# Five value buffers, squares inside the odd output run, a prologue with the scale groups first, in a two-layer decoder step

### What does this kernel compute?

```python
for l in range(DEPTH):                      # DEPTH = 2
    mod = cmod @ W['ada_w'][l] + W['ada_b'][l]
    sh1, sc1, g1, sh2, sc2, g2 = [m[:, None, :] for m in jnp.split(mod, 6, axis=-1)]
    hm = _rmsnorm(x, W['norm_mix_g'][l]) * (1.0 + sc1) + sh1
    if l % 2 == 0:
        out, (k, v, lf, cb) = _even_mixer(hm, e, fox_attend, conv_init(e), W)
    else:
        out, S = _odd_mixer(hm, o, pos, ret_init(o), ret_chunk, W)
    x = x + g1 * out
    hf = _rmsnorm(x, W['norm_ffn_g'][l]) * (1.0 + sc2) + sh2
    ff = (jax.nn.silu(hf @ W['w_ffn_gate'][l]) * (hf @ W['w_ffn_up'][l])) @ W['w_ffn_down'][l]
    x = x + g2 * ff
```

### What does the change do?

Four things, in one kernel:

- Values: units 11 and 13 go into two more buffers (the key pages' `kp` and a part of `QB`, free once all key products are made), so units 12, 14 and 15 find the old buffers free earlier. The last `ov` job moves into step 31, the jobs around it shift by a step. SP issues all key pages before value units 3 and 4.
- Odd output run: six of the eight squares of the norm that follows it are made inside the run, behind the block split two ahead, each once its tile of X is updated.
- Prologue: the groups of the scale come first, then those of the shift. The fourth group is loaded behind the first two weight blocks, and its `adr` and `ada` jobs stand halfway through the first pair of products. `modulate_first` is cut accordingly.
- Loads: the cosine and sine tables come after four weight blocks; the forget weights `wf` and the bias `bfg` are issued on ACT after the second `adr` copy, and the `conv_sample` store after the first modulation. The jobs behind them wait for them there.

```diff
+V_AT = {17: 0, 20: 1, 22: 2, 24: 3, 27: 4, 28: 5, 30: 6, 31: 7}
+GATHER_AT = {19: 0, 21: 1, 23: 2, 25: 3, 28: 4, 30: 5, 31: 6}
+LATE_SLOT = {11: 3, 12: 2, 13: 4, 14: 0, 15: 1}
+def value_slot(u):
+    return LATE_SLOT.get(u, u % 3)
+FIRST_GROUPS = (2, 3, 0, 1)
...
         def value_page(u, j):
-            return vp_c[:, j] if u % 3 == 2 else (vp_a, vp_b)[u % 3][:, j, 1]
+            s = value_slot(u)
+            return (vp_a[:, j, 1], vp_b[:, j, 1], vp_c[:, j], kp[:, j], QB[:, 2 + j])[s]
...
+            elif u in (11, 13):
+                eng.wait_ge(prod_ready, NPG)
+            elif u == 12:
+                eng.wait_ge(v_used, 5)
+            elif u == 14:
+                wait_job(eng, ("ov", 4))
+            elif u == 15:
+                eng.wait_ge(v_used, 6)
...
-            for g in range(ADA_FIRST):
+            for g in range(ADA_FIRST - 1):
                 ada_rows_early(g)
                 if g > 0:
                     ada_turn(g - 1)
-            ada_turn(ADA_FIRST - 1)
+            ada_turn(ADA_FIRST - 2)
...
                 for k in range(kt):
+                    if halfway and k == kt // 2:
+                        halfway()
                     pe.wait_ge(ready, before + k + 1)
...
-            for dst, src in rows:
+            for dst, src in rows[:N_VEC_LOADS]:
                 act.dma_start(dst, src).then_inc(rows_loaded, 16)
-            store(act, A["conv_sample"][0, :, 0:CW - 2, :], A["state_conv"][0, :, 1:CW - 1, :])
...
-            for g in range(ADA_FIRST):
+            for g in range(ADA_FIRST - 1):
                 take_rows(g)
+                if g == 1:
+                    for dst, src in rows[N_VEC_LOADS:]:
+                        act.dma_start(dst, src).then_inc(bulk_loaded, 16)
...
             modulate(0)
+            act.wait_ge(bulk_loaded, 16 * N_BULK_LOADS)
+            n.up(f(wf_hi[:], wf[:], ACT.Copy), lf_act)
+            store(act, A["conv_sample"][0, :, 0:CW - 2, :], A["state_conv"][0, :, 1:CW - 1, :])
...
                     for q in range(KD):
                         ahead(out_start(2) + q + 2)
+                        if q == 2:
+                            spare_states_left(act)
+                        if q >= 2:
+                            squares(3, q - 2, q - 1)
...
-            spare_states_left(act)
-            squares(3)
+            squares(3, KD - 2)
...
-            sp.dma_start(con[:, P:], A["consts"][:, P:]).then_inc(x_loaded, 16)
+            sp.dma_start(con[:, P:C_COS], A["consts"][:, P:C_COS]).then_inc(x_loaded, 16)
+            sp.dma_start(con[:, C_KDEC:], A["consts"][:, C_KDEC:]).then_inc(x_loaded, 16)
...
-            key_pages(4, 56)
+            key_pages(4, 64)
             values(3, 5)
-            key_pages(56, 64)
```

More of the change, by code:

```diff
@@ L93, with value_loads @@
 DN_AT = {16: 0, 26: 1}
[L95 to L99, removed]
+V_AT = {17: 0, 20: 1, 22: 2, 24: 3, 27: 4, 28: 5, 30: 6, 31: 7}
+GATHER_AT = {19: 0, 21: 1, 23: 2, 25: 3, 28: 4, 30: 5, 31: 6}
+V_LOAD_AT = {9: ((2, (0, 1)),), 10: ((2, (2, 3)),), 18: ((3, (3,)), (4, (3,))), 21: ((5, (3,)), (6, (3,))),
+             23: ((7, (3,)), (8, (3,))), 25: ((9, (3,)), (10, (3,)), (11, (3,)), (13, (3,))),
+             28: ((12, (3,)), (14, (3,))), 29: ((15, (3,)),)}
+LATE_SLOT = {11: 3, 12: 2, 13: 4, 14: 0, 15: 1}
+def value_slot(u):
+    return LATE_SLOT.get(u, u % 3)
+def value_loads(u):
+    return sum(value_slot(i) == value_slot(u) for i in range(u + 1))
 PER_STEP = 3
@@ L108, in pages_of, with group_at @@
     return range(min(PER_STEP * x, NPG), min(PER_STEP * x + PER_STEP, NPG))
+FIRST_GROUPS = (2, 3, 0, 1)
+def group_at(s):
+    return FIRST_GROUPS[s] if s < ADA_FIRST else s
 def half_slot(x):
@@ L191, in psum_jobs @@
     jobs += norm(0)
-    for g in range(ADA_FIRST):
+    for g in range(ADA_FIRST - 1):
         jobs += [(("adr", g), "A")] + ([(("ada", g - 1), "D")] if g else [])
-    jobs += [(("ada", ADA_FIRST - 1), "D")] + [(("flT", c), "A") for c in range(2)]
+    jobs += [(("ada", ADA_FIRST - 2), "D"), (("adr", ADA_FIRST - 1), "A"), (("ada", ADA_FIRST - 1), "D")]
+    jobs += [(("flT", c), "A") for c in range(2)]
     for m in range(3, N_OUT_EVEN):
@@ L240, in psum_jobs @@
                 jobs += [(("ov", V_AT[x]), "A")]
-    jobs += [(("og", NB - 2), "D"), (("ov", NB - 1), "A"), (("og", NB - 1), "D")]
+    jobs += [(("og", NB - 1), "D")]
     for g in range(ADA_EVEN, ADA_LATE, 2):
@@ L557, in build @@
         x_loaded, rows_loaded, pages_loaded = sem("x_loaded"), sem("rows_loaded"), sem("pages_loaded")
+        bulk_loaded, trig_loaded = sem("bulk_loaded"), sem("trig_loaded")
         raw_loaded = [sem(f"raw_loaded{i}") for i in range(4)]
         k_page = [sem(f"k_page{i}") for i in range(4)]
-        v_unit = [sem(f"v_unit{i}") for i in range(3)]
+        v_unit = [sem(f"v_unit{i}") for i in range(5)]
         early_loaded = [sem(f"early_loaded{i}") for i in range(4)]
@@ L635, in value_unit @@
             for j in js:
-                page(eng, 4 * u + j, cache_v, value_page(u, j), v_unit[u % 3])
+                page(eng, 4 * u + j, cache_v, value_page(u, j), v_unit[value_slot(u)])
         def wait_job(eng, name):
@@ L662, in build @@
             ra, rd = ra + a, rd + d
-        N_ROW_LOADS, G_FFN = 13, (5, 47)
+        N_VEC_LOADS, N_BULK_LOADS, G_FFN = 11, 2, (5, 47)
         X_BEFORE = (0, 8, 32, 56, 80)
@@ L775, in _ @@
             bank = open_job("xs")
-            pe.wait_ge(x_loaded, 64)
+            pe.wait_ge(x_loaded, 80)
             for k in range(KD):
@@ L785, in _ @@
             bank = open_job("vec")
-            pe.wait_ge(rows_loaded, 16 * N_ROW_LOADS)
+            pe.wait_ge(rows_loaded, 16 * N_VEC_LOADS)
             turn(bank[:, 0:V_ROWS], rows_v[:], V_ROWS)
@@ L837, in _, with last_early_group @@
                     ada_turn(g - 1)
-            ada_turn(ADA_FIRST - 1)
+            ada_turn(ADA_FIRST - 2)
+            def last_early_group():
+                ada_rows_early(ADA_FIRST - 1)
+                ada_turn(ADA_FIRST - 1)
             def product(j, slot, kt, hi, lo, first=0):
@@ L848, in product, with first_pair @@
                 return mm
-            def first_pair(ready, before, n0, kt, hi, lo, base_a, base_d):
+            def first_pair(ready, before, n0, kt, hi, lo, base_a, base_d, halfway=None):
                 for k in range(kt):
+                    if halfway and k == kt // 2:
+                        halfway()
                     pe.wait_ge(ready, before + k + 1)
@@ L978, in _ @@
             base = runs["in_even"][0]
-            first_pair(h_ready, 0, N_IN_EVEN, KD, H_hi, H_lo, base, 0)
+            first_pair(h_ready, 0, N_IN_EVEN, KD, H_hi, H_lo, base, 0, last_early_group)
             forget_gates()
@@ L1095, in past_values @@
                 for u in (2 * b, 2 * b + 1):
-                    pe.wait_ge(v_unit[u % 3], 64 * (u // 3 + 1))
+                    pe.wait_ge(v_unit[value_slot(u)], 64 * value_loads(u))
                     for j in range(4):
@@ L1127, in _ @@
             wait_emptied(pe, "cumT")
+            pe.wait_ge(trig_loaded, 16)
             pe.wait_ge(rows_clear, 4)
@@ L1177, in _ @@
                         conv_out(CONV_OUT_AT[x])
-            gather(NB - 2)
-            past_values(NB - 1)
             gather(NB - 1)
@@ L1406, in _ @@
                     (bfg[:], A["b_forget"].broadcast_to((P, HEADS)))]
-            assert len(rows) == N_ROW_LOADS
-            for dst, src in rows:
+            assert len(rows) == N_VEC_LOADS + N_BULK_LOADS
+            for dst, src in rows[:N_VEC_LOADS]:
                 act.dma_start(dst, src).then_inc(rows_loaded, 16)
-            store(act, A["conv_sample"][0, :, 0:CW - 2, :], A["state_conv"][0, :, 1:CW - 1, :])
-            act.wait_ge(x_loaded, 64)
+            act.wait_ge(x_loaded, 80)
             n.up(f(cn_silu[:], cn[:], ACT.Silu), c_silu)
@@ L1437, in modulate @@
                 for k in range(KD):
+                    if i == 0 and k == KD // 2:
+                        take_rows(ADA_FIRST - 1)
                     act.wait_ge(scaled_ready, KD * i + k + 1)
@@ L1474, in _ @@
             squares(0)
-            act.wait_ge(rows_loaded, 16 * N_ROW_LOADS)
-            n.up(f(wf_hi[:], wf[:], ACT.Copy), lf_act)
-            for g in range(ADA_FIRST):
+            for g in range(ADA_FIRST - 1):
                 take_rows(g)
+                if g == 1:
+                    for dst, src in rows[N_VEC_LOADS:]:
+                        act.dma_start(dst, src).then_inc(bulk_loaded, 16)
             for i in range(2):
@@ L1664, in _ @@
                         value_unit(act, u, js)
-            value_unit(act, 2 * NB - 1, (3,))
-            past_values(NB - 1)
             def gates(layer):
@@ L1943, in ada_mod @@
             def ada_mod(g):
-                n.up(v.tensor_tensor(mod[:, 4 * g:4 * g + 4, :],
+                t0 = 4 * group_at(g)
+                n.up(v.tensor_tensor(mod[:, t0:t0 + 4, :],
```

(62 more changed lines are left out.)

### What did one profiled run look like?

One profiled execution on the slowest core, in us unless ns is written; L12 is line 12 of the kernel. 1 busy time (PEld: TensorE's weight loads), 2 busy tenths in 40 slices (PEclk: granted clock), 3 DMA queues, 4 the chain that ended last, 5 costly groups with the idle time before them and its releaser, 6 DMA issues.

```text
span 1828.7 us, 32415 instructions
## 1 busy us (share of the span) xinstructions
PE 1738.9 (95%) x13140; PEld 1558.0 (85%) x13140; DVE 852.9 (47%) x1534; ACT 578.1 (32%) x847; POOL 218.7 (12%) x231
## 2 busy tenths in 40 slices
PE   4899998889999999999999999999998999999998
PEld 3799765558999999998979878798687999999998
DVE  2489657526323233334517546366474433333334
ACT  2323245224431222223324424334323432222223
POOL 1000188303000000001001201102111000000002
PEclk7799899898999999999999999999999899999999
DMA  7654375756435435422323716236643233333221
GB/s 252 206 167 152 116 208 164 228 174 228 130 91 185 165 92 180 163 78 82 99 81 109 214 53 191 92 109 210 241 150 93 58 92 93 93 91 92 83 77 63
DMA packets 288329, 248.92 MB, mean 136 GB/s; under 512 B 9256, under 2 KB 240072, under 8 KB 288207
## 3 DMA queue, kind: packets, MB, share of 16 engines
q1 hardware_dynamic: 265156, 177.91, 32.2%
q0 software_dynamic: 15824, 58.99, 9.3%
q10 hardware_dynamic: 7235, 10.42, 1.7%
HBM read 224.05 MB, written 23.70 MB: 135 GB/s over the span
## 4 chain that ended last, share of the span: by engine, by line
PE 89%; DVE 3%; POOL 2%; issue 2%; ACT 1%; ACTq 1%; DMA 1%; SPq 0%; DVEq 0%; POOLq 0%
PE product L846 65%; PE product L861 6%; PE job L726 2%; PE job L1365 2%; PE job L1348 2%; PE job L720 1%; PE job L759 1%; PE job L1019 1%; POOL sqa L2492 1%; PE job L1340 1%; PE job L1259 1%; PE job L1031 1%; PE job L804 1%; PE job L1239 1%; PE job L1248 1%
## 5 line engine op out<-in xcount | busy, mean ns | idle before, releaser
L846 PE MATMUL product<-H_hi,w_lo 128*128 128x260 f32 x2368 | 674.7, 285 | 3.0 <-ACT gate L1391 2.9
L846 PE MATMUL product<-H_lo,w_hi 128*128 128x260 f32 x2368 | 669.4, 283 | 0.0
L846 PE MATMUL product<-H_hi,w_hi 128*128 128x260 f32 x2368 | 668.8, 282 | 0.0
L846 PEld LDWEIGHTS product<-H_hi,w_lo 128*128 128x128 f32 x2368 | 446.2, 188 | 16.4 <-issue 16.0
L846 PEld LDWEIGHTS product<-H_hi,w_hi 128*128 128x128 f32 x2368 | 446.9, 189 | 0.0
L846 PEld LDWEIGHTS product<-H_lo,w_hi 128*128 128x128 f32 x2368 | 446.6, 189 | 0.2
L1841 DVE TENSOR_TENSOR w_lo<-raw,w_hi 128x1024 fp32r<-128x1024 f32 (+2 forms) x244 | 279.5, 1146 | 169.5 <-ACT w_hi L1391 168.2
L1391 ACT ACTIVATE w_hi<-raw 128x1024 fp32r<-128x1024 f32 (+2 forms) x244 | 238.1, 982 | 197.4 <-PE product L846 145.1
L846 PE MATMUL product<-G_hi,w_lo 128*128 128x260 f32 x912 | 261.9, 287 | 5.9 <-DVE X L1938 2.5
L846 PE MATMUL product<-G_lo,w_hi 128*128 128x260 f32 x912 | 260.0, 285 | 0.0
L846 PE MATMUL product<-G_hi,w_hi 128*128 128x260 f32 x912 | 259.6, 285 | 0.0
(11 more groups left out here) (355 smaller groups left out, 2177.5 us busy)
## 6 DMA issues: line engine op xcount, KB each, us to landing
spare<-in_ada_w POOLq DMA_DIRECT2D x24, 1024.0 KB, 9.3
raw<-in_w_in_odd SPq DMA_DIRECT2D x48, 512.0 KB, 3.8
raw<-in_w_ffn_gate SPq DMA_DIRECT2D x44, 512.0 KB, 4.1
raw<-in_w_ffn_up SPq DMA_DIRECT2D x44, 512.0 KB, 3.7
kp<-in_cache_k SPq DMA_DIRECT2D x64, 256.0 KB, 2.9
raw<-in_w_ffn_down SPq DMA_DIRECT2D x32, 512.0 KB, 4.1
st<-in_state_ret POOLq DMA_DIRECT2D x28, 512.0 KB, 4.4
out_ret_sample<-st POOLq DMA_DIRECT2D x28, 512.0 KB, 5.0
```

Of the source, the lines that this page charges most:

```text
L846: mm = pe.matmul(Gp[slot][:, c, 0:CH], w[:, j, k, :], x[:, (first + k) % KD, cols], start=k == 0 and p == 0, stop=k == kt - 1 and p == 2)
```

### What were the times without the change?

| what | before |
|---|---|
| median of 3 runs | 1831.8 us (1825.12 to 1832.57) |
| the profiled execution | 1830.48 us, span 1828.7 us |
| PE busy | 1738.9 us (95%) |
| DVE, ACT, POOL busy | 852.9, 578.1, 218.7 us |
| mean granted TensorE clock | 0.965 |
| HBM traffic | 224.05 MB read, 23.70 MB written |

### Did it help?

Faster: a run takes 1.1% less time than it did.

| what | before | after |
|---|---|---|
| median | 1830.99 us (1825.12 to 1832.57, 4 runs) | 1812.09 us (1805.37 to 1819.09, 4 runs) |
| ratio to before | 1 | 0.989 (95% interval 0.9854 to 0.9927) |
| span of the profiled execution | 1828.7 us | 1817.3 us |
| mean granted TensorE clock in it | 0.965 | 0.967 |

The kernel became 1.1% faster: 18.9 us by the medians, 20.1 us by the ratio (interval 13.4 to 26.7 us), where 28 us had been forecast. The time lies in the forecast range. The profiled execution of the change is its slowest (1819.09 us). The other three took 1805 to 1813 us at granted clocks of 0.973 to 0.976, so part of the 11.4 us between the two spans is the clock of one execution.

The account below looks back on a forecast made before the run. PE is busy for 95% of the span, so only its waits can be won: prologue 6.5, attention 12 and odd output run 9.5 sum to 28 us, giving 1804 us, range 1794 to 1818.

Parts of the forecast that it names:

- Attention: Stretches 300 to 350 and 400 to 450: key pages first and two more buffers remove most of PE's idling, 12 us.
- Odd output run: From last product to sum over partitions: six squares inside the run win 8.5 us, plus up to 1.5 us; 9.5 us counted.
- The other part of the forecast: Sum over partitions behind the odd output run: up to 1.5 us more, since TensorE idles less before the 4.43 us job.
- The feared wait of ScalarE for the stores of the states: Inside the odd output run: ScalarE's new waits for these stores hold back the weight splits; no separate size.
- Prologue: Before and inside the first pair: 5 us from the start, 2.5 from the fourth group, about 1 us against; 6.5 us.
- return inside the first pair: First pair: the fourth group's rows and turning run where PE waits for VectorE's tiles, 2.5 us of 4.5 kept.
- The fear that issuing the `conv_sample` store among the first splits costs 4.80 us: First products: the store issued on ScalarE among the first splits holds them up by its 4.80 us.
- the earlier norm: Kernel start: bias load, conv_sample store and tables leave the way to the first activation, 5 of the 8.9 us won.

### Why was the prediction right in its direction and too large in its sum?

The change made the kernel 18.9 us faster (1830.99 to 1812.09 us by the medians; ratio 0.989, interval 0.9854 to 0.9927, which is 20.1 us), where 28 us were forecast. **The main cause of what was gained is the value part**, the key pages issued first together with two more buffers for past values: put alone on the kernel before it gave 9.7 us (ratio 0.9947, interval 0.9929 to 0.9965, or 6.4 to 13.0 us). The squares alone gave 5.1 us (0.9972, interval 0.9958 to 0.9986, or 2.6 to 7.7 us), and the prologue alone 2.6 us (0.9986, interval 0.9965 to 1.0006, which holds zero). The three add up to 17.4 us against the 20.1 us of the change, by the same measure; the intervals leave room for some us of help or hindrance between them, but show none.

- **Attention, forecast 12 us, measured 9.7 us: right in its mechanism, and the interval holds 12 us.** In the profiled executions the stretch from step 17 of the attention to the output products became 9.8 us shorter with the value part alone (102.67 to 92.86 us) and 8.8 us in the change. The forecast took TensorE's idle time in two windows (9.4 and 7.2 us) and supposed that most of it goes. Two things work. In the kernel before, SyncE issued the last key pages behind two value units that had to wait for their buffers, GpSimd stood 10.96 us for a page, VectorE 9.32 us behind it, and TensorE 3.94 us behind VectorE. And the last value units waited for a buffer to be used before they could be loaded; the extra buffers, with the steps shifted to use them, took 6.2 us from the last five steps and what follows them (35.11 to 28.90 us). What the forecast missed: a wait of 2.6 to 2.9 us for the last page of a value unit that ScalarE issues is new, and TensorE's waits for ScalarE's copies in the attention (`PTS`: 8.9 us before, 9.7 us after) remain, so the window from 300 to 350 us still has 7.2 us of idle time in the changed kernel. It also treated page order and buffers as two gains that add. They don't: over the stretch from step 17 the page order alone gave 2.9 us, the buffers and shifted steps alone nothing (0.1 us lost), both 9.8 us; the times of those kernels (2.9, 2.7 and 9.7 us faster) point the same way within wide intervals. With late key pages the shifted steps cost 6.4 us in the middle of the attention, since VectorE's split of the first output weights stands behind the late page's product; with early key pages but unshifted steps TensorE waits 4.01 us for the value unit that is now issued later.
- **Odd output run, forecast 9.5 us, measured 5.1 us alone (2.6 to 7.7 us): the saved waiting was mis-sized.** The forecast read 11.95 us from a row at 1401.51 us, as the last product, to the sum over partitions at 1413.46 us. The chain of waits had left TensorE two blocks before the end, for the engine that began the squares; TensorE's own timeline shows products until 1407.2 us and then 6.23 us of waiting. Of these the change leaves 0.54 us: 5.7 us of waiting gained, not 8.5. The other part of the forecast, up to 1.5 us since TensorE idles less before the sum, was on the small side: the sum took 4.42 to 4.43 us in all five profiled executions without the squares and 2.52, 3.29 and 2.52 us in the three with them, and in two of these three the jobs and products behind it were faster too. From the start of the run to the first product behind the next pair the gain was 9.9 us in the execution with the squares alone (56.91 to 47.02 us) and 6.7 us in that of the change. That the first comes near the forecast's 9.5 us is luck: too much waiting and too little clock cancel. The feared wait of ScalarE for the stores of the states didn't come: inside the run each weight split waited for products (at most 2.44 us, as before) and never for a store.
- **Prologue, forecast 6.5 us, measured 2.6 us (1.1 us lost to 6.4 us gained): this step failed.** The forecast said that the fourth group's rows leave the path to the first product and "return inside the first pair, where PE waits for VectorE's tiles", with 2.5 of 4.5 us kept. The first product did start 6.1 us earlier (61.58 to 55.45 us), yet the pair ended 1.1 us later (76.06 to 77.16 us; 77.02 us with the prologue alone). There were no gaps to fill: in the kernel before, TensorE was busy for all 14.48 us of the pair. So the group cut the pair in two: rows (1.90 us), ScalarE's copy (0.60), turning (1.04), bias, scaled tile and low part follow one another, because tiles 4 to 7 need its result, 6.64 us in all where it had cost about 4.7 us ahead of the pair (3.57 us of rows, 1.1 us of turning). Each half then begins at the lower clock (granted clock 0.59 from 55.45 to 60 us, 0.64 from 69.78 to 74 us, and 1.00 at the end of each). With the group put back ahead of the pair and all else as in the change, the pair ended at 76.10 us and the kernel took 1806.96 us, no slower than the change. The fear that issuing the `conv_sample` store among the first splits costs 4.80 us didn't come true: it took 0.79 us there.
- **Nor did the earlier norm pay, for which the forecast counted 5 us.** ScalarE's 8.9 us of issuing did leave the start, but the wait for x and the constants remained, so that the sum over partitions began only 2.7 us earlier (27.67 to 24.98 us). Those 2.7 us then went in the transfers and in the clock. With all four groups ahead the last rows ended only 0.5 us earlier than before (52.75 against 53.26 us), behind waits for weights of 3.10 and 1.22 us; the turning behind them took 3.53 us at a granted clock of 0.50, against 2.25 us at 0.84; and the first product started at 61.56 us against 61.58 us before. From the time the first weight buffer is free until the first products, the transfers run at up to 410 GB/s, and the change sends the forget weights (512 KB) in this same stretch. How much of the delay is theirs was not measured.

How much of the remaining 2.6 us of the prologue is real is open: the traces show none of it by the end of the first pair, and the interval holds zero. What the change loses against the forecast is therefore mostly the prologue's early start and the odd run's waiting.

### What carries over to other kernels?

Before a job is moved into a stretch of products "where the engine waits anyway", look in the engine's timeline whether it waits there at all, and ask whether the later products need its result: if they do, the job doesn't fill gaps, it splits the stretch, and its whole latency through all engines is paid at full price. Read the end of a stretch from the timeline of the engine itself, since the chain of waits may leave it before its last instruction. And where a queue issues in order, look for transfers that could go but stand behind one that can't; such an order, the buffers and the steps that use them are one change, since each of them alone may only move the wait.

### What did the runs show of the hardware?

- In the trace of before, the 128x260 matmuls of the first pair start every 0.216 us until 67.6 us and every 0.12 us after it (the first gap apart). The window from 60 to 68 us had a granted clock of 0.52, that from 68 to 76 us had 1.00, which are the levels of 1.2 and 2.4 GHz; ahead of the pair TensorE had waited 6.1 us for its first tile. By the Trainium skill, "TensorE: Matmul & The Clock Gate", section "Wait — 56ns, not 53.3ns?", back-to-back matmuls start N / 1.2 GHz apart at the lower level and N / 2.4 GHz + 2.5 ns at the higher, an estimate of 217 and 111 ns for 260 columns: the first agrees with the trace, the second is less than the 120 ns measured here, where each matmul has a weight load of its own, and the measurement decides.
- A wait of TensorE can cost more than itself. Behind 6.23 us of waiting at the end of the odd output run the sum over partitions took 4.43 us at a granted clock of 0.50; behind 0.54 us the same 20 matmuls took 2.52 us in two profiled executions (granted clock 0.84 in one of them, from 1404.6 to 1412 us) and 3.29 us in a third (0.60 from 1402 to 1412 us).
- Executions of one and the same kernel differ with this clock: the change took 1805.37 us at 0.976 and 1819.09 us at 0.967. That is more than the prologue or the squares brought, so effects of this size had to be read from stretches of the trace and from ten runs.
